# A two-block transformer kernel: wide sums, parted modulation sums, and added TensorE products at the transitions

**Trace summary.** The page is one execution under the profiler, slowest core; times in us unless marked ns, Lnnn a source line. Parts: engine busy times, 40 slices in busy tenths (PEclk is TensorE's granted clock), DMA queues, the critical chain, the costliest instruction groups (busy, mean ns, idle before and its releaser), DMA issues.

```text
span 1846.0 us, 33909 instructions
## 1 busy us (share of the span) xinstructions
PE 1760.6 (95%) x14140; PEld 1717.7 (93%) x14140; DVE 1245.1 (67%) x1784; ACT 905.2 (49%) x1490; POOL 103.0 (6%) x61
## 2 busy tenths in 40 slices
PE   4799999999999999999999999999799999999997
PEld 3799889999999999999999999999799999998897
DVE  7996899696667667667667656655564565655653
ACT  8454445454555445445445445434544654555543
POOL 0002331123200000000000000000000000000000
PEclk9899999899979999999999999999799999999998
DMA  9798788587817656656666655544145433653331
GB/s 377 300 406 301 243 269 289 188 284 265 307 55 245 222 195 229 218 197 229 216 201 227 217 187 183 183 161 160 58 161 175 145 126 134 232 196 117 110 116 46
DMA packets 103255, 377.15 MB, mean 204 GB/s; under 512 B 11584, under 2 KB 11968, under 8 KB 102976
## 3 DMA queue, kind: packets, MB, share of 16 engines
q1 hardware_dynamic: 103104, 374.99, 58.6%
HBM read 372.85 MB, written 2.10 MB: 203 GB/s over the span
## 4 chain that ended last, share of the span: by engine, by line
PE 86%; DVE 8%; issue 3%; DMA 1%; ACT 1%; DVEq 0%; SPq 0%; ACTq 0%
PE ps L580 25%; PE ps L581 24%; PE ps L582 24%; DVE ada_acc L1495 3%; PE ps L689 2%; PE ps L631 2%; PE ps L611 1%; DMA raw<-in_ada 1%; PE ps L723 1%; PE ps L708 1%; PE ps L731 1%; DVE w_lo L1480 1%; DVE probs L1626 1%; PE ps L673 1%; DVE stats L1600 1%
## 5 line engine op out<-in xcount | busy, mean ns | idle before, releaser
L580 PE MATMUL ps<-h_hi,w_hi 128*128 128x256 f32 x3264 | 946.1, 290 | 12.1 <-DVE h_lo L1562 6.2
L581 PE MATMUL ps<-h_lo,w_hi 128*128 128x256 f32 x3264 | 929.6, 285 | 0.0
L582 PE MATMUL ps<-h_hi,w_lo 128*128 128x256 f32 x3264 | 929.1, 285 | 0.0
L1480 DVE TENSOR_TENSOR w_lo<-raw,w_hi 128x1024 fp32r<-128x1024 f32 x481 | 587.9, 1224 | 312.7 <-ACT w_hi L1084 310.0
L1084 ACT ACTIVATE w_hi<-raw 128x1024 fp32r<-128x1024 f32 x512 | 539.8, 1056 | 427.9 <-PE ps L582 402.0
L580 PEld LDWEIGHTS ps<-h_hi,w_hi 128*128 128x128 f32 x3264 | 632.4, 194 | 18.2 <-issue 15.1
L581 PEld LDWEIGHTS ps<-h_lo,w_hi 128*128 128x128 f32 x3264 | 632.6, 194 | 1.1
L582 PEld LDWEIGHTS ps<-h_hi,w_lo 128*128 128x128 f32 x3264 | 632.3, 194 | 0.0
L1495 DVE SCALAR_TENSOR_TENSOR ada_acc<-raw,c_act,ada_acc 128x1024 f32<-128x1024 f32 x180 | 236.0, 1323 | 4.4 <-DMA raw<-in_ada 0.8
L580 PE MATMUL ps<-g_hi,w_hi 128*128 128x256 f32 x704 | 199.4, 283 | 3.7 <-DVE g_lo L1862 3.7
L582 PE MATMUL ps<-g_hi,w_lo 128*128 128x256 f32 x704 | 198.6, 282 | 0.0
(11 more groups left out here) (220 smaller groups left out, 1347.0 us busy)
## 6 DMA issues: line engine op xcount, KB each, us to landing
raw<-in_weights SPq DMA_DIRECT2D x512, 512.0 KB, 4.2
raw<-in_ada SPq DMA_DIRECT2D x192, 512.0 KB, 4.9
x<-in_x SPq DMA_DIRECT2D x1, 2048.0 KB, 13.9
out_y<-x SPq DMA_DIRECT2D x3, 512.0 KB, 2.8
consts<-in_consts SPq DMA_DIRECT2D x1, 798.0 KB, 7.9
out_y<-x SPq DMA_DIRECT2D x2, 256.0 KB, 3.1
params<-in_params SPq DMA_DIRECT2D x1, 504.0 KB, 6.4
probs<-in_pos_q SPq DMA_DIRECT2D x1, 128.0 KB, 2.0
```

The lines of the kernel that those rows point to most:

```text
L580: nc.tensor.matmul(out, wh, hi[:, k, :], start=start, stop=False)
L581: nc.tensor.matmul(out, wh, lo[:, k, :], start=False, stop=False)
L582: last = nc.tensor.matmul(out, wl, hi[:, k, :], start=False, stop=stop)
L1480: V.tensor_tensor(w_lo[:, h % W_SLOTS, :], raw[:, raw_slot("w", h), :], w_hi[:, h % W_SLOTS, :].bitcast(F32), ALU.subtract).then_inc(lo_dv ...
```

**Timings so far.**

| | us |
|---|---|
| three runs, median | 1850.67 |
| profiled execution, its own time | 1848.06 |
| profiled execution, span | 1846.0 |
| TensorE busy | 1760.6 (95%) |
| VectorE busy | 1245.1 (67%) |
| ScalarE busy | 905.2 (49%) |
| last sum of `y1` done, first feed-forward product | 502.9, 529.95 |
| last sum of `y2` done, first product of the second block | 1309.0, 1333.50 |
| mean granted TensorE clock (share of full) | 0.966 |

**Reference program.**

```python
mod = silu(c) @ ada_w + ada_b                       # 2048 -> 6 * 2048
sh_a, sc_a, g_a, sh_f, sc_f, g_f = split(mod, 6)
h = rms_norm(x, attn_pre_norm) * (1 + sc_a) + sh_a
y = hybrid_mixer(h, ...)      # q and kv latents are rms-normalised too
x = x + g_a * rms_norm(y, attn_post_norm)
h = rms_norm(x, ffn_pre_norm) * (1 + sc_f) + sh_f
y = conv_geglu_ffn(h, ...)    # 2048 -> 2*5632 -> 2048
x = x + g_f * rms_norm(y, ffn_post_norm)
# second block: h = rms_norm(x, norm_g); sparse and banded attention; x + out; final norm
```

**Change tried.**

- `x1` and `x2` are summed by wide products (all partitions get the sum), and the root and the reciprocal work on 128x256; `x0`, `q` and `kv` change the other way, to one-column sums of 128x2 and a widening.
- The modulation sums 4, 5, 6 and 7 are parted in 4, 4, 4 and 8 pieces and set between units; sum 6 moves from the transition into the output projection, for which its 15 loads are drawn into 11 slots.
- `root_table` loads ScalarE's table of the square root ahead of three transitions.
- `keep_going` issues products of a high weight tile with itself into a bank that nobody reads: 10, 24 and 24 of them in each of two transitions.
- The last feed-forward group's first four units take tile after tile as each arrives, where they waited for all four.

```diff
-        + [1] * 15 + [0])
+        + [2, 1, 2, 1, 2, 1, 1, 1, 2, 1, 1] + [0] * 5)
...
+            def keep_going(h, n):
+                pe.wait_ge(*lo_done(h))
+                for _ in range(n):
+                    nc.tensor.matmul(ps[:, TRANS, 0:S], w_hi[:, h % W_SLOTS, 0:P], w_hi[:, h % W_SLOTS, 0:S],
+                                     start=True, stop=True)
...
-            mean_square("x0", KT)
+            for k in range(KT):
+                token_sums("x0", k)
             mod_sum(0)
             pe.wait_ge(bias_ready, 8)
+            widen("x0")
...
                 if j:
                     token_sums("y1", j - 1)
+                if 11 <= j < 15:
+                    mod_sum(6, j - 11, 4)
             token_sums("y1", KT - 1)
+            keep_going(H_FF, 10)
             widen("y1")
-            mod_sum(6)
-            for k in range(KT):
-                token_sums("x1", k)
-            widen("x1")
+            keep_going(H_FF, 24)
+            mean_square("x1", KT)
+            keep_going(H_FF, 24)
...
-            mod_sum(7)
             for j in range(2 * FF_LAST):
                 unit(U_FFL + j, range(KT), h_hi, h_lo)
-            pe.wait_ge(g_lo_done, FF_TILES)
+            u = U_FFL + 2 * FF_LAST
+            for t in range(FF_LAST):
+                pe.wait_ge(g_lo_done, FF_GROUP * FF_FULL + t + 1)
+                for j in range(4):
+                    if t == 0:
+                        bank_free(u + j)
+                        pe.wait_ge(*lo_done(half_of(u + j)))
+                    product(UNIT_FIRST[u + j] + t, ps[:, BANK[u + j], 0:S], t, g_hi, g_lo, t == 0, t == FF_LAST - 1)
...
+            keep_going(H_IN2, 10)
             widen("y2")
-            for k in range(KT):
-                token_sums("x2", k)
-            widen("x2")
+            keep_going(H_IN2, 24)
+            mean_square("x2", KT)
+            keep_going(H_IN2, 24)
...
             def root(stage):
                 n = NORM[stage]
-                act.wait_ge(mean_ready, n + 1)
-                nc.scalar.activation(rstd[:, n % 2, :], rstd[:, n % 2, :], ACT.Sqrt).then_inc(root_ready, 1)
+                act.wait_ge(sq_used, SQ[stage] + KT)
+                nc.scalar.activation(rstd[:, n % 2, :], ps[:, NORM_BANK[stage], 0:S], ACT.Sqrt, bias=eps_col[:, 0:1],
+                                     scale=1.0 / D).then_inc(root_ready, 1)
...
+            def root_table():
+                nc.scalar.activation(table_out[:, :], eps_col[:, :], ACT.Sqrt)
...
             token_mean("y1")
+            lo(H_O_B + KT - 1 + 4)
+            token_invert("y1")
             residual("y1")
-            mod_out(6)
-            token_mean("x1")
+            invert("x1")
             modulate("x1", lambda k: scale_cols[:, 2, k:k + 1], SH_F)
```

More of the change, by code:

```diff
@@ L305, in build_program @@
         sub_r = sb("sub_r", [P, 16])
-        token_r = sb("token_r", [P, 5, 2])
+        token_r = sb("token_r", [P, 6, 2])
+        table_out = sb("table_out", [P, 1])
         eps_col = sb("eps_col", [P, 1])
@@ L482, in build_program @@
         SUB_BANKS = [2, 3, 4, 6]
-        NORM_BANK = dict(x0=6, q=5, kv=6, y1=6, x1=7, y2=7, x2=6, x3=5)
+        NORM_BANK = dict(x0=6, q=4, kv=4, y1=6, x1=7, y2=7, x2=6, x3=5)
         TOK_BANKS = [5] * 8 + [2, 3, 4, 5] + [5, 5, 5, 2]
@@ L518, in build_program @@
         SCALED = dict(y1=0, y2=len(CHUNKS))
-        TOKEN = dict(y1=0, x1=1, y2=2, x2=3, x3=4)
-        WIDE_BANK = dict(y1=5, x1=3, y2=2, x2=3, x3=2)
+        TOKEN = dict(x0=0, q=1, kv=2, y1=3, y2=4, x3=5)
+        TOKEN_TILES = dict(x0=KT, q=4, kv=2, y1=KT, y2=KT, x3=KT)
+        TOKEN_COLUMN = dict(x0=0, q=0, kv=8, y1=0, y2=0, x3=0)
+        WIDE_BANK = dict(x0=7, q=6, kv=6, y1=5, y2=2, x3=2)
+        WIDE_COLUMN = dict(x0=0, q=0, kv=S, y1=0, y2=0, x3=0)
         NORM = dict(x0=0, q=1, kv=2, y1=3, x1=4, y2=5, x2=6, x3=7)
+        FEATURES = dict(x0=D, q=512, kv=256, y1=D, y2=D, x3=D)
         HN = dict(x0=0, x1=16, x2=32)
@@ L525, in wide @@
         def wide(stage):
-            return ps[:, WIDE_BANK[stage], 0:S]
+            return ps[:, WIDE_BANK[stage], WIDE_COLUMN[stage]:WIDE_COLUMN[stage] + S]
         block = ctx.enter_context(nc.Block())
@@ L602, in unit, with mod_sum @@
                     product(t, out, k, hi, lo, n == 0, n == len(tiles) - 1)
-            def mod_sum(n):
+            def mod_sum(n, part=0, parts=1):
                 v, first, end = SUMS[n]
[L607 to L610, removed]
+                if part == 0:
+                    pe.wait_ge(ada_used, 1 + max(ADA_AT[v, b, KT - 1] for b in range(first // SLAB, end // SLAB)))
+                    if n >= 2:
+                        pe.wait_ge(mod_ready, n - 1)
+                size = (end - first) // parts
+                for f in range(first + size * part, first + size * part + size):
                     last = nc.tensor.matmul(ps[:, SCORE + n % 2, f:f + 1], ada_acc[:, v % 2, f * P:f * P + P],
                                             mean_mat[:, 0:1], start=True, stop=True)
-                last.then_inc(mod_summed, 1)
+                if part == parts - 1:
+                    last.then_inc(mod_summed, 1)
             def sum_square(stage, k, slot, first=False, last=False):
@@ L630, in token_sums @@
                 for a in range(2):
-                    last = nc.tensor.matmul(ps[:, NORM_BANK[stage], KT * a + k:KT * a + k + 1],
+                    at = TOKEN_COLUMN[stage] + TOKEN_TILES[stage] * a + k
+                    last = nc.tensor.matmul(ps[:, NORM_BANK[stage], at:at + 1],
                                             squares_in(SQ[stage] + k)[:, a * P:a * P + P], mean_mat[:, 0:1],
@@ L639, in widen @@
                 for a in range(2):
-                    last = nc.tensor.matmul(ps[:, WIDE_BANK[stage], a * P:a * P + P],
+                    last = nc.tensor.matmul(wide(stage)[:, a * P:a * P + P],
                                             token_r[:, TOKEN[stage], a:a + 1].broadcast_to([P, P]), con("ident"),
@@ L773, in sub_widen @@
                     last.then_inc(sub_wide, 1)
-            pe.wait_ge(zeros_ready, 2)
+            pe.wait_ge(zeros_ready, 3)
             pe.wait_ge(inputs_loaded[3], 16)
@@ L817, in _ @@
                 if j == 6:
-                    mean_square("q", 4)
+                    for k in range(4):
+                        token_sums("q", k)
                 elif j == 8:
-                    mean_square("kv", 2)
+                    pe.wait_ge(mean_ready, TOKEN["q"] + 1)
+                    for k in range(2):
+                        token_sums("kv", k)
+                    widen("q")
+                elif j == 10:
+                    widen("kv")
                 elif j == 9:
-                    pe.wait_ge(mean_ready, NORM["q"] + 1)
                     pe.wait_ge(unit_evac, U_IN_B + KR + 1)
@@ L847, in _ @@
                     diff(14 + g)
-                elif g == 5:
+                if g == 2:
                     pe.wait_ge(exps_done, M_MLA)
-                    mod_sum(4)
+                if g in (2, 3, 4, 5):
+                    mod_sum(4, g - 2, 4)
+                if g == 5:
                     sub_sums()
@@ L873, in _ @@
                     step(m_maps, j - 1)
-                if j == 13:
+                if j == 11:
                     pe.wait_ge(exps_done, M_B)
-                    mod_sum(5)
+                if 11 <= j < 15:
+                    mod_sum(5, j - 11, 4)
             for j in range(KT):
@@ L911, in _ @@
                     unit(u + j, range(FF_GROUP), g_hi, g_lo)
-            mod_sum(7)
+                    if g == FF_FULL - 1 and j >= 8:
+                        mod_sum(7, j - 8, 8)
             for j in range(2 * FF_LAST):
                 unit(U_FFL + j, range(KT), h_hi, h_lo)
-            pe.wait_ge(g_lo_done, FF_TILES)
+            u = U_FFL + 2 * FF_LAST
[6 more added lines that the diff above has]
+                    product(UNIT_FIRST[u + j] + t, ps[:, BANK[u + j], 0:S], t, g_hi, g_lo, t == 0, t == FF_LAST - 1)
             for j in range(KT):
-                unit(U_FFL + 2 * FF_LAST + j, range(FF_LAST), g_hi, g_lo)
+                if j >= 4:
+                    unit(u + j, range(FF_LAST), g_hi, g_lo)
                 if j >= 4:
@@ L1103, in root @@
                 n = NORM[stage]
-                act.wait_ge(mean_ready, n + 1)
-                nc.scalar.activation(rstd[:, n % 2, :], rstd[:, n % 2, :], ACT.Sqrt).then_inc(root_ready, 1)
+                act.wait_ge(sq_used, SQ[stage] + KT)
+                nc.scalar.activation(rstd[:, n % 2, :], ps[:, NORM_BANK[stage], 0:S], ACT.Sqrt, bias=eps_col[:, 0:1],
+                                     scale=1.0 / D).then_inc(root_ready, 1)
             def token_root(stage):
-                act.wait_ge(mean_ready, NORM[stage] + 1)
+                act.wait_ge(mean_ready, TOKEN[stage] + 1)
                 r = token_r[:, TOKEN[stage], :]
-                nc.scalar.activation(r, r, ACT.Sqrt, bias=eps_col[:, 0:1], scale=1.0 / D).then_inc(root_ready, 1)
```

(57 more changed lines are left out.)

**Effect.** New time over old: 0.9893, so faster.

| | before | after |
|---|---|---|
| median of all runs, us | 1851.22 (1847.46 to 1852.44, 4 runs) | 1830.83 (1830.67 to 1831.01, 4 runs) |
| profiled execution: its own time, span, us | 1848.06, 1846.0 | 1830.76, 1829.0 |
| mean granted clock over the span | 0.966 | 0.989 |

The ratio of the times is 0.9893, with a 95% interval of 0.9876 to 0.991: 20.4 us faster by the medians. The forecast was 1831 us, 1825 to 1838.

A forecast was written before the change was run, and what follows sets the result against it. TensorE was taken to bound the kernel nearly everywhere, so time without weight products counts. 10 + 9 + 4.8 + 0.7 - 3 - 2 = 19.5 us gained, so 1831 us, range 1825 to 1838.

The forecast's parts named there:

- the sums follow the squares: First transition: wide sums follow the squares, statistics end near 516.5 us, first split tile near 520.3 instead of 529.8.
- The gain of the first transition, 10 us: Attention to feed-forward: wide sums replace 64 one-column sums of 13.67 us and a modulation sum leaves; 10 us gained.
- The gain of the second, 9 us: Feed-forward to second block: wide sums replace one-column sums of 13.82 us, table load gone ahead; 9 us gained.
- the 1.28 us of the table load: Second transition: the 1.28 us table load goes ahead, counted within the 9 us gain.
- the 24 products behind the sums: Both transitions: 2.9 us at full clock, 5.1 at half, under root and reciprocal; can take back about 1 us each time.
- keeping TensorE going holds the clock: Transitions: kept-up TensorE should hold or regain the clock; VectorE's 0.79 us a tile then sets the pace; at most 2 us.
- token sums and widening for the first, query and latent norms cost about 2 us: First, query and latent norms: token sums and widening, with interrupted product streams, cost about 2 us.
- the sixth modulation sum costs 3 us among products: Modulation sum of 6.62 us, moved out of the first transition, costs about 3 us again among products.
- its way to be slower: 15 loads in 11 slots starve weights, or half-clock added products, with one-column start sums, take back 20 us: 1856 us; slower 0.03.
- 4.8 us from the last feed-forward group: Last feed-forward group: 36 products of ready tiles fill its 3.68 us wait and the low clock after goes; 4.8 us.
- 0.7 us from the table load ahead of the last norm: Last transition: the table load gone from it gives 0.7 us.

**Why the time came out as forecast, and where the steps missed.**

The kernel went from 1851.2 to 1830.8 us, 20.4 us faster, and 1831 was forecast. The main cause is the form of the second normalisation's sums in the two transitions: with the one-column sums put back and no added products the kernel took 1842.7 us, against 1831.1 for wide sums without added products, so the wide form is worth 11.6 us, of which the two traces show 10.2 in the transitions and the first units behind them. The query and latent norms on 128x2 are worth 4.8 us (1835.6 without), the last feed-forward group's tile-by-tile start 3.5 us (1834.35 without), and the added products 0.3 us, less than the runs can tell (1831.1 without). These make 20.2 us. Two of them hang together: with one-column sums the added products took 6.0 us off (1842.7 to 1836.7, with executions 8 us apart), and the wide form then another 5.9, so 11.9 us is what the two are worth together, and the split depends on the order. Of the rest only the moved modulation sum has a run, and it costs; the table loads, the other parted sums and the first norm were not run by themselves. Differences of 1 or 2 us between these kernels are not settled by the runs. The total was right because steps that missed did so in both directions, and that is in part luck.

- **That the sums follow the squares, and the first split tile of the feed-forward layer is there near 520.3 us.** Right: its low part was done at 520.49. The reason given was incomplete. The sum took the wide form to be quick by itself. But back to back the two forms take the same time at either clock: in wide form the records, two to a tile, follow each other every 0.216 us at full clock and every 0.427 at half (0.43 and 0.85 us a tile), in one-column form, four to a tile, every 0.111 and 0.213 (0.45 and 0.85 us a tile). What differs is the clock the engine has meanwhile. With one-column sums running back to back and no added products it was at 0.50 all the time; with added products ahead of them it fell to 0.50 while they ran (511.6 us); with wide sums and no added products it fell at 505.7 us and was back at 512.5, while they ran.
- **The gain of the first transition, 10 us.** Measured 8.4 us from the last sum of `y1` to the first product (27.0 us became 18.6) and about 1.2 more in the first units: by the first convolution step behind them the kernel was 10.5 us ahead. Right.
- **The gain of the second, 9 us.** Measured 5.5 us (24.5 became 19.0), and 1.3 in the first units. Two terms were mis-sized. The sums gained 6.1 us: they now end 2.5 us after the residual does, where they ended 8.6 us after it. And the 1.28 us of the table load brought nothing, since the residual ends 12.4 us after the last sum of `y2`, where it ended 12.1 us after it: ten added products stood there instead, at half clock (2.48 us), and the widening began 1.4 us after its reciprocal was done. The forecast had charged about 1 us each time for the 24 products behind the sums; those were done 1.2 us or more ahead of the first product and cost nothing.
- **That keeping TensorE going holds the clock, worth up to 2 us in each transition.** The clock was held in the first (1.00 in all of 505 to 525 us), and without the added products the first units ran at half clock for 3.4 us again. The traces put the loss without them at 1.1 us in the first transition and 1.3 in the second, within the forecast. But the total did not move, 1831.1 without them; in the trace 1.6 us came back in the second block, where there was less half clock. So the traces bear this step out and the times do not.
- **That token sums and widening for the first, query and latent norms cost about 2 us, with the interrupted streams.** Wrong in sign for the latents: they gave 4.8 us. The step failed because it counted TensorE's instructions alone. On VectorE the 1.74 us reciprocal and four multiplications of 3.80 us (1.65 after) stood ahead of the first step of a rotation, TensorE waited 4.4 us for that step, and the clock was at half behind the wait. For the first norm a small cost was there: its one-column sums took 13.8 us, 0.21 us each as at half clock, and the first product came 0.6 us later.
- **That the sixth modulation sum costs 3 us among products.** Its four pieces cost that (0.76 us each, 3.0 together), but drawing its 15 loads into 11 slots filled VectorE to 19.1 of 20 us and cost TensorE 2.6 us of idle time, and for 3.4 us of that stretch the clock was at half. The lead of 6.6 us ahead of the output projection was 0.9 at its end, 5.7 us less. The forecast had named this load as its way to be slower, and left it out of the sum. The other parts of that way came too, in small: the added products at half clock ahead of the second widening (1.4 us) and the one-column sums at the start (0.6 us). The 1856 us given for it does not add up: 1831 and the 20 us taken back make 1851. With the sum and its loads back where they were, the kernel took 1823.3 us; of the 7.6 us its trace shows 1.5 as the move's own, and the rest in places that the edit doesn't touch.
- **4.8 us from the last feed-forward group.** Measured 3.5 by the times and 4.1 by the traces. The wait of 3.7 us became 0.6, and the half clock behind it is gone.
- **0.7 us from the table load ahead of the last norm.** From the last sum to the end 11.4 us became 10.2, so 1.2: the widening there also ran at the higher clock, 0.71 us for four records where it took 1.22.
- **Not in the forecast.** The second block lost 2.1 us between its first product and its last sum, though nothing in it but the last table load was changed: half clock for 6.83 us from 1644.3 and for 3.41 us from 1681.8, where the kernel before has 3.41 us from 1664.5.

The traces alone show 17.0 us, not 20.4. The profiled execution of before took 1848.06 us, 3.2 less than the median of its runs. In it, products of some stretches followed each other every 118.3 ns on the mean (640 to 660 us, 900 to 940 us), where the kernel after has 120.0 there. Over the whole span, against 120 ns for each gap between 110 and 126 ns from one weight product to the next, this comes to 4.5 us saved before and 1.1 after. Why, and whether other executions do the same, stays open.

The Trainium skill's page "TensorE: Matmul & The Clock Gate" (section "What's actually happening") has two clocks for the engine, 1.2 and 2.4 GHz, set by how busy it has been recently. The two levels agree with these traces: their records of the granted clock hold only 0.50 and 1.00, and the values between are means over a window. That a busy engine gets the higher one does not hold here if busy is read from the profile: in the kernel with one-column sums and no added products it was busy in all of 512 to 522 us and stayed at 0.50. The measurement decides.

**What to carry to other kernels.**

A chain of small matmuls that looks fully busy can run at half clock from end to end: read the granted clock of the stretch before you price an instruction, and compare two forms of a sum at the clock that each of them gets: here they cost the same at the same clock. Before adding work to keep an engine warm, try the form of the real work that does the same; added products that sit ahead of a needed result can hold it back when the clock has fallen already, here by 1.4 us. When work is moved out of a gap, price the loads and the other engine's share that move with it: here the sum cost 3 us where it went, and its loads 2.6 us of idle TensorE on top.

**What the runs showed of the hardware.**

- In the kernel before, TensorE was busy without a pause for 20 us at a granted clock of 0.50 (505 to 525 us, one-column f32 products). In the kernel with wide sums and no added products, wide f32 products that came as squares arrived, with idle time between them, saw the clock return to 1.00 (0.69 in 502 to 512 us, 0.97 in the next 10).
- A 128x256 reciprocal on VectorE took 1.74 to 1.75 us, a 128x2 one 0.16; a root of 128x256 on ScalarE took 0.47 us, and its table load 1.28 us.
- Two multiply-adds of 128x1024 on VectorE took 4.58 us together where one takes 1.27 us, while GpSimd subtracted a weight half. In the timeline of the kernel after:

```profile
450.00 4.58 DVE L1542 SCALAR_TENSOR_TENSOR ada_acc<-raw,c_act,ada_acc 128x1024 f32<-128x1024 f32 x2
450.49 3.01 POOL L2110 TENSOR_TENSOR w_lo<-raw,w_hi 128x1024 fp32r<-128x1024 f32 x1 [5.68 <-ACT w_hi L1122]
```

The Trainium skill's page "SBUF — State Buffer" (section "SBUF: two separate sides") states that VectorE and GpSimd share a pair of ports under an exclusive lock, for GpSimd operations against VectorE operations with two SBUF inputs among others, and that the loser blocks for the whole instruction. The trace agrees: the two operations took 2.0 us longer than twice 1.27, about what is left of the 3.01 us once the first one is done.
